# Reordered waits and products in the feed-forward layers, and a head norm whose sums over tiles move to GpSimd

### Which function is being tuned?

```
for i in range(2):
    x = x + 0.5 * swiglu(rmsnorm(x, norm_ffn1[i]), ffn1_w_in[i], ffn1_w_out[i])
    h = rmsnorm(x, norm_mix[i])
    m = gated linear attention (i = 0)  or  mixer_retention(h, ...) (i = 1)
    x = x + m
    x = x + 0.5 * swiglu(rmsnorm(x, norm_ffn2[i]), ffn2_w_in[i], ffn2_w_out[i])
    x = x + sigmoid(rmsnorm(x) @ ple_w_gate[i]) * (p[i] @ ple_w_proj[i])

def headnorm(x, g):          # x: one head of retention, 512 features a token
    mu = mean(x); xc = x - mu
    return xc * rsqrt(mean(xc * xc) + eps) * g
```

### Which lines change?

In the feed-forward layers: (1) step 3, where the first out unit of part 0 enters after an in unit (`opens`), product 7 of old goes ahead of product 1 of new on PE; (2) the wait for `taken` at step 0 moves from ahead of product 1 to ahead of product 2; (3) the tail's units 0 and 1 do their blocks 0 to 2 first, one after the other, and then block 3 of each; (4) on DVE, `add_half` of product 1 of a new out unit comes ahead of `second_sum` of old (at steps 13 and 23, where old is an in unit, `second_sum` is between them; at step 3 the old order stays; elsewhere there is nothing between them).

In retention: POOL adds the four output tiles (three additions of 128x576 into `rtp`, `output_sum`, behind the DMAs of q = 1), and `mean` is two matmuls; ACT's squares go to four buffers with no wait on PE, POOL adds them (three additions, `square_sum`, behind the loads of the next head's tables and ahead of its query rotation), and `variance` is two matmuls, at (9, 3), in the last head after unit 4.

```diff
+def opens(units, c):
+    return 0 < c < len(units) and units[c].kind == "out" and units[c].part == 0 and units[c - 1].kind == "in"
+for c_ in range(N_UNITS):
+    if opens(ffn_units(0, 0), c_):
+        PE_ORDER[c_ - 1, 7], PE_ORDER[c_, 1] = PE_ORDER[c_, 1], PE_ORDER[c_ - 1, 7]
...
+    rsquares = [sq[:, 0, :], sq[:, 1, :], sqsum[:, :], rms[:, :]]
...
             def mean():
-                pe.wait_ge(S("ro_out"), count("ro_out", R(5, 5)))
                 pe.wait_ge(S("rstate_out"), count("rstate_out", R(2, 2)))
-                for vb in range(4):
-                    for a in range(2):
-                        last = nc.tensor.matmul(ps[:, 4 + a, 0:TH], lhsT=ones[:, :],
-                                                rhs=ro[:, vb, a * TH:(a + 1) * TH],
-                                                start=(vb == 0), stop=(vb == 3))
+                pe.wait_ge(S("ro_sum"), count("ro_sum", R(3, 6)))
+                for a in range(2):
+                    last = nc.tensor.matmul(ps[:, 4 + a, 0:TH], lhsT=ones[:, :], rhs=rtp[:, a * TH:(a + 1) * TH],
+                                            start=True, stop=True)
                 last.then_inc(S("rmean"), 1)
-            def variance(vb):
-                if vb == 0:
-                    pe.wait_ge(S("rcent"), count("rcent", R(4, 4)))
-                pe.wait_ge(S("rsq"), count("rsq", R(vb + 1, 4)))
+            def variance():
+                pe.wait_ge(S("rcent"), count("rcent", R(4, 4)))
+                pe.wait_ge(S("ro_sum"), count("ro_sum", R(6, 6)))
                 for a in range(2):
-                    last = nc.tensor.matmul(ps[:, 4 + a, 0:TH], lhsT=ones[:, :], rhs=sq[:, vb % 2, a * TH:(a + 1) * TH],
-                                            start=(vb == 0), stop=(vb == 3))
-                last.then_inc(S("rvar" if vb == 3 else "rsq_read"), 1)
+                    last = nc.tensor.matmul(ps[:, 4 + a, 0:TH], lhsT=ones[:, :],
+                                            rhs=rsquares[0][:, a * TH:(a + 1) * TH], start=True, stop=True)
+                last.then_inc(S("rvar"), 1)
...
-                (8, 0): [lambda: new_states(3, 1)], (8, 1): [mean], (9, 0): [lambda: variance(0)],
-                (9, 1): [lambda: variance(1)], (9, 2): [lambda: variance(2)], (9, 3): [lambda: variance(3)],
+                (8, 0): [lambda: new_states(3, 1)], (8, 1): [mean], (9, 3): [variance],
...
-                    0: [lambda: new_states(3, 1)], 1: [mean], 3: [lambda: variance(0), lambda: variance(1)],
-                    4: [lambda: variance(2), lambda: variance(3)]})
+                    0: [lambda: new_states(3, 1)], 1: [mean], 4: [variance]})
...
                     new, old, _, _ = stage(units, c)
-                    if c == 0:
-                        for k in range(2):
-                            pe.wait_ge(S(f"taken{(u + k).mod(2)}"), count(f"taken{(u + k).mod(2)}", (u + k).div(2)))
-                    if new:
+                    if new and not opens(units, c):
                         first_products(new, units)
                     if old:
                         pair_product(old, 7, "out6", old.v + 1, later_blocks(old, units, 5))
+                    if new and opens(units, c):
+                        first_products(new, units)
                     if new:
                         second_products(new, units)
...
+                    if c == 0:
+                        for k in range(2):
+                            pe.wait_ge(S(f"taken{(u + k).mod(2)}"), count(f"taken{(u + k).mod(2)}", (u + k).div(2)))
                     if new:
                         pair_product(new, 2, "out2", new.v, later_blocks(new, units, 4))
-                for m in range(NB):
-                    unit(n + m // 2, u + m, lambda r, k: plain[r][:, k, :], TAIL, w0=TAIL * (m % 2),
-                         before=(lambda k: pe.wait_ge(S("hid_low"), count("hid_low", j0 + k + 1))) if m == 0 else None)
+                hidden = lambda k: pe.wait_ge(S("hid_low"), count("hid_low", j0 + k + 1))
+                for ks in (range(TAIL - 1), (TAIL - 1,)):
+                    for m in range(2):
+                        unit(n, u + m, lambda r, k: plain[r][:, k, :], TAIL, w0=TAIL * m, before=hidden, ks=ks)
+                for m in range(2, NB):
+                    unit(n + m // 2, u + m, lambda r, k: plain[r][:, k, :], TAIL, w0=TAIL * (m % 2))
...
                 act.wait_ge(S("rcent"), count("rcent", R(vb + 1, 4)))
-                if vb >= 2:
-                    act.wait_ge(S("rsq_read"), count("rsq_read", R(vb - 1, 3)))
-                nc.scalar.activation(sq[:, vb % 2, :], ro[:, vb, :], ACT.Square).then_inc(S("rsq"), 1)
+                nc.scalar.activation(rsquares[vb], ro[:, vb, :], ACT.Square).then_inc(S("rsq"), 1)
...
+                if new and new.kind == "out" and not closes(old) and not opens(units, c):
+                    add_half(new, 1, 0, 1)
                 if old and closes(older):
                     second_sum(old)
                 if new:
-                    if new.kind == "out" and not closes(old):
+                    if opens(units, c):
                         add_half(new, 1, 0, 1)
                     low(new, 2)
...
+            def output_sum():
+                pool.wait_ge(S("ro_out"), count("ro_out", R(5, 5)))
+                nc.gpsimd.tensor_tensor(rtp[:, :], ro[:, 0, :], ro[:, 1, :], ALU.add).then_inc(S("ro_sum"), 1)
+                for vb in (2, 3):
+                    pool.wait_ge(S("ro_sum"), count("ro_sum", R(vb - 1, 6)))
+                    nc.gpsimd.tensor_tensor(rtp[:, :], rtp[:, :], ro[:, vb, :], ALU.add).then_inc(S("ro_sum"), 1)
+            def square_sum():
+                for k, (a, b, squares) in enumerate(((0, 1, 2), (2, 3, 4), (0, 2, 4))):
+                    pool.wait_ge(S("rsq"), count("rsq", R(squares, 4)))
+                    if k == 2:
+                        pool.wait_ge(S("ro_sum"), count("ro_sum", R(5, 6)))
+                    nc.gpsimd.tensor_tensor(rsquares[a], rsquares[a], rsquares[b], ALU.add).then_inc(S("ro_sum"), 1)
...
                 if q == 1:
                     store_prompt()
+                    output_sum()
             if not last_head:
                 for b in range(4):
                     next_states(b)
             if not last_head:
                 load_tables(i + 1)
+            square_sum()
             if not last_head:
                 rotate(u + 8, lambda k, per: R(k + per, per), rz, rq, 1, 1, "rot_q1")
```

### What did one profiled run look like?

One profiled execution on the slowest core, in us unless ns is written; L12 is line 12 of the kernel. 1 busy time (PEld: TensorE's weight loads), 2 busy tenths in 40 slices (PEclk: granted clock), 3 DMA queues, 4 the chain that ended last, 5 costly groups with the idle time before them and its releaser, 6 DMA issues.

```text
span 2733.4 us, 51631 instructions
## 1 busy us (share of the span) xinstructions
PE 2652.7 (97%) x19134; PEld 2525.8 (92%) x19134; DVE 1781.4 (65%) x2803; ACT 1336.6 (49%) x2376; POOL 1382.5 (51%) x1493
## 2 busy tenths in 40 slices
PE   8999999999899999999999999999999999999997
PEld 7999999988889999999999999797888799999996
DVE  7887866654448787757878865352535257787865
ACT  6565554332246566555665653232222236565553
POOL 4777743442226778713777754030302125777732
PEclk9999999999999999999999999999999999999998
DMA  4323322221122333232233334242333332323331
GB/s 133 90 88 103 94 93 79 64 79 56 40 70 77 102 90 95 89 102 70 80 102 95 86 104 149 102 143 86 125 103 133 115 101 71 100 85 105 91 100 53
DMA packets 109049, 255.78 MB, mean 94 GB/s; under 512 B 12496, under 2 KB 37216, under 8 KB 108800
## 3 DMA queue, kind: packets, MB, share of 16 engines
q1 hardware_dynamic: 96192, 206.73, 24.6%
q0 software_dynamic: 12608, 45.75, 4.6%
HBM read 227.65 MB, written 24.77 MB: 92 GB/s over the span
## 4 chain that ended last, share of the span: by engine, by line
PE 64%; DVE 5%; ACT 3%; issue 2%; DVEq 0%; ACTq 0%; POOL 0%
PE ps L1035 30%; PE ps L586 13%; PE ps L608 12%; PE ps L890 1%; ACT wh L1163 1%; PE ps L954 1%; PE ps L898 1%; DVE wl L1739 1%; DVE ff_x_low L1960 1%; PE ps L875 1%; PE ps L974 1%; DVE ff_hidden_sums L2084 1%; PE ps L964 1%; PE ps L918 1%; DVE ff_x_sums L1952 0%
## 5 line engine op out<-in xcount | busy, mean ns | idle before, releaser
L1981 DVE TENSOR_TENSOR wl<-ps,wh 128x512 fp32r<-128x512 f32 (+1 forms) x480 | 303.2, 632 | 133.8 <-POOL wh L2704 64.5
L1739 DVE TENSOR_TENSOR wl<-raw,wh 128x1024 fp32r<-128x1024 f32 x168 | 228.8, 1362 | 212.2 <-ACT wh L1163 207.0
L1163 ACT ACTIVATE wh<-raw 128x1024 fp32r<-128x1024 f32 x169 | 178.4, 1056 | 337.2 <-PE ps L608 168.5
L1035 PE MATMUL ps<-ff_x_low,wh 128*128 128x288 f32 x1152 | 339.9, 295 | 0.0
L1035 PE MATMUL ps<-ff_x_high,wl 128*128 128x288 f32 x1152 | 339.1, 294 | 0.0
L1035 PE MATMUL ps<-ff_x_high,wh 128*128 128x288 f32 x1152 | 338.9, 294 | 0.0
L1339 ACT ACTIVATE ps<-ff_w_sums 128x512 f32<-128x512 f32 (+1 forms) x352 | 190.9, 551 | 262.9 <-POOL ff_w_sums L2728 262.1
L608 PE MATMUL ps<-xh,wh 128*128 128x288 f32 x1248 | 297.3, 320 | 15.5 <-DVE wl L1739 11.2
L608 PE MATMUL ps<-xh,wl 128*128 128x288 f32 x1248 | 270.1, 298 | 0.0
L608 PE MATMUL ps<-xl,wh 128*128 128x288 f32 x1248 | 268.7, 297 | 0.0
L1981 DVE TENSOR_TENSOR ff_more_low<-ps,ff_more_high 128x512 fp32r<-128x512 f32 (+1 forms) x348 | 218.8, 629 | 75.3 <-POOL ff_more_high L2704 58.3
(11 more groups left out here) (386 smaller groups left out, 7350.8 us busy)
## 6 DMA issues: line engine op xcount, KB each, us to landing
raw<-in_w SPq DMA_DIRECT2D x169, 512.0 KB, 3.6
raw<-in_w SPq DMA_DIRECT2D x288, 256.0 KB, 2.6
raw<-in_w SPq DMA_DIRECT2D x192, 192.0 KB, 2.4
rS<-in_s_ret POOLq DMA_DIRECT2D x28, 512.0 KB, 6.6
out_ret_s<-rS POOLq DMA_DIRECT2D x28, 512.0 KB, 3.9
x<-in_xT SPq DMA_DIRECT2D x8, 288.0 KB, 6.0
out_yT<-x SPq DMA_DIRECT2D x8, 288.0 KB, 2.5
S<-in_s_hgrn POOLq DMA_DIRECT2D x4, 512.0 KB, 3.8
```

The costliest lines, as they stand in the source:

```text
L1035: last = nc.tensor.matmul(bank(w, q), lhsT=slot(w, q, wt)[:, t], rhs=rhs, start=(k == 0 and (wt, r) == (0, 0) and q in (1, 5, 2)), stop=(k ...
L1163: nc.scalar.activation(wh[:, n.mod(2), :], raw[:, r, :], ACT.Copy).then_inc(S("hi_made"), 1)
L1739: nc.vector.tensor_tensor(wl[:, n.mod(2), :], raw[:, n.mod(NRAW), :], wh[:, n.mod(2), :], ALU.subtract)\
L1981: nc.vector.tensor_tensor(slot(w, q, 1)[:, c], src[:, c], slot(w, q, 0)[:, c], ALU.subtract)\
```

### How fast was the old version?

| | us |
|---|---|
| runs | 2738.07, 2738.96, 2739.45 (median 2738.96) |
| the profiled execution | 2735.27 |
| its span, first to last instruction | 2733.4 |
| PE busy in the span | 2652.7 (97%) |
| mean granted clock of PE | 0.991 of full speed |

### What did the forecast say?

PE bounds the kernel, busy in 97% of the span. Retention 24.0 - 6.6 - 2.7 = 14.7 us plus feed-forward 5.8 gives 20.5 us off 2738.96: 2718 us, range 2706 to 2729.

### Faster or slower?

New time over old: 0.9929, so faster.

| | before | after |
|---|---|---|
| median of four runs, us | 2738.52 | 2720.62 |
| lowest to highest | 2734.56 to 2739.45 | 2718.14 to 2722.59 |
| the profiled execution, us | 2735.27 | 2721.3 |
| its span | 2733.4 | 2719.5 |

The ratio is 0.9929, with a 95% interval of 0.9917 to 0.9942: faster, by 0.0071 x 2738.5 = 19.4 us (the two medians are 17.9 apart). The forecast was 2718, 20.5 us less, with a range of 2706 to 2729. So time and direction came out as forecast. The terms of the sum did not all: that the total came out so near is in part luck, since misses of opposite sign cancel. That is what the experiments are about.

A forecast was written before the change was run, and what follows sets the result against it.

The forecast's parts named there:

- The work that goes: Retention's mean and variance on PE: removed matmuls save 23.2 us, an old wait for ACT's square 0.8; together 24.0.
- The mean's sums are hidden: Retention's mean: POOL's three additions end near 1765.4, PE asks at 1774.40; cost nothing.
- The variance's stall: PE at the variance, three heads: waits for POOL's sums, which take turns with DVE's gated; 2.2 us each, 6.6 together.
- What follows the variance: Behind the variance, three heads: POOL's rotation and low parts come later; costs 0.9 us a head, 2.7 together.
- Rival (b): Behind the variance: the new stall lowers PE's clock, 3.4 us lost; 2722 for one head, 2729 for three; chance 0.17.
- Rival (a): Variance: POOL isn't held up, stall 0.3, no later cost; 2710 (0.13), or 2700 if feed-forward waits go whole (0.06).
- (c): Between the variance and the low parts POOL becomes the bound; 13.7 us slower, 2753; chance 0.03.
- (d): Waits only change their names and the stall eats the work saved; gain under 5 us, 2736; chance 0.05.
- add_half: Feed-forward steps 13 and 23: DVE's earlier add_half brings PE one DVE slot, 0.36 us each, 2.9 in four layers.
- The swap at step 3: Feed-forward step 3: product 7 earlier on PE gains 0, since DVE is behind; bounds 0 to 0.8.
- taken: Feed-forward step 0: moving the wait gains 0.2 us a layer, 0.8 in four; PE then waits for low weights.
- The tail: Feed-forward tail: 0.83 wait for the low part goes, about 0.3 for unit 0's bank comes; gain 2.1 us, four layers.

The follow-up runs named there:

- ret_only: The change's retention edits alone, feed-forward layers as in the kernel before; 0.9950 of before (0.9938 to 0.9962).
- gated_after_sums: The whole change, but DVE starts its four gated instructions only when POOL's three sums of the squares have ended; 0.9915 of before.
- var_later: The whole change, but in the first three heads PE takes the variance two quarters (24 matmuls, 3.2 us) later; 0.9898 of before.
- ffn_only: The change's feed-forward edits alone, retention as in the kernel before; 0.9977 of before (0.9968 to 0.9985).
- swap_tail_undone: The whole change, but PE's order at step 3 and in the tail's units 0 and 1 as before; feed-forward 2.8 us, retention 16.3 us shorter than before.

### Why was the prediction right, point by point?

**The work that goes** was right: 23.2 us of matmuls and 0.8 of old idle time. In `ret_only`, 13.5 measured + 5.9 of stalls + 3 x 1.6 of slow clock is 24.2.

**The mean's sums are hidden:** right, with the durations of the forecast (1.41, and 2.91 for two), and 11.5 us for four heads against 11.6.

**The variance's stall** was right in place, size and cause: 1.97 in three heads against 2.2 taken and 1.8 to 2.6 in bounds, 5.9 us against 6.6. `gated_after_sums` shows the cause: with `gated` out of the way the same three sums take 1.41 to 1.43 each. The Trainium skill's rule (SBUF — State Buffer, "SBUF: two separate sides"), that one instruction holds the shared port pair until it ends, agrees with these rows. The order of the turns, which the forecast took as a toss-up, shows in the second and third `gated` of after, taken singly:

```profile
1782.58 1.99 DVE L2387 SCALAR_TENSOR_TENSOR ro<-ro,small,rg 128x576 f32<-128x576 f32 x1
1784.49 1.98 DVE L2387 SCALAR_TENSOR_TENSOR ro<-ro,small,rg 128x576 f32<-128x576 f32 x1
```

They end at 1784.57 and 1786.47, 0.61 after POOL's first and second sum each (1783.96, 1785.86). So the two engines alternate, and DVE had the first turn (1781.85 against 1781.91). For that case the forecast gave a stall of 2.6. It was 1.97 because a turn of DVE lengthened a sum by 0.3 to 0.6 us (2.05, 1.94 and 1.73 against 1.41) and not by 0.75: the size of a turn was wrong, and the middle value of 2.2 hid it.

**What follows the variance** failed. The step said 0.9 a head; in after nothing was lost there, PE's wait for `rv` ahead of the projection is 0.22, as it was 0.23 before. The likely reason is that the stall and the slow clock had put PE back by as much. Where they went, waits came: 1.83 a head in `gated_after_sums`, 1.18 in `var_later`. But each of these kernels also puts something back itself (`gated`, or the variance), so how much of these waits the step's own mechanism would give isn't shown. Such a term belonged to the rival without a stall and not to the forecast with one: a PE that is already late hides it.

**Rival (b), the slow clock,** is the other failure. It got 0.17 and was set against the forecast; in fact both happened in all three heads of after. Its price was twice too high: 3.4 lost a head was worked out from 6.8 us at half clock, and the stretches here last 3.4 us, so 1.67 is lost. The missing knock-on (2.7), the smaller stall (0.7) and the slow clock (-5.0) make -1.6 together; 14.7 became 13.0. The total was right by luck, because errors of opposite sign met. "PE is otherwise busy around the variance" was no argument against (b).

**Rival (a)** fell by the stall, **(c)** by POOL's idle time: in after its rotation ended at 1793.5 and its low parts began at 1798.85, after 5.36 us idle. **(d)** fell by the total.

**Feed-forward.** 5.8 us forecast, 6.0 measured (6.3 in `ffn_only`), of which about 0.3 is the third layer's slow stretch. Here too two misses cancel. `add_half`: 0.71 to 0.35, 2.9 us as forecast. The swap at step 3: 0, as forecast, and for the reason given; a change of DVE's order did remove that wait. `taken`: 0.8 was forecast, nothing measured; the wait of 0.88 for `wl` that took its place is longer than the forecast's 0.7. The tail: 2.1 was forecast, 2.7 measured by the waits, about 0.2 more by the stages. Its term was mis-sized at the wait for unit 0's bank, which is 0.15 and not 0.3:

```profile
379.32 0.43 PE L619 MATMUL ps<-ff_tail_high,wl 128*128 128x288 f32 x2
379.89 0.51 PE L597 MATMUL ps<-ff_tail_high,wh 128*128 128x288 f32 x2
```

The second of the pair at 379.32 ends at 379.75, and PE goes on 0.14 later.

### What carries over to other kernels?

Before moving work from a busy PE to an idle POOL, look at what DVE does at that moment: with four two-input instructions ready on DVE, POOL's additions took 1.7 to 2.05 us instead of 1.41, and the consumer close behind them waited. The sums of the mean, far from their consumer, gave 11.5 us; the same sums close to theirs gave 1.5, and moving the consumer by 12 to 24 matmuls gave most of the rest, for a change of one line.

A wait for an engine that works through a backlog gets shorter when that engine's order changes: two moves in DVE's list gave 8.8 us. Reordering the waiting engine helps only where it puts more work ahead of the wait. In the tail 18 matmuls were put ahead and gave 2.7 us; for the variance 24 were, and the stall went. At steps 3 and 0 PE has the same matmuls as before ahead of the instruction that DVE releases last, and the reordering gave nothing. And when a stall is removed, count what the waiting engine's lateness had been hiding.

### What did the hardware show?

A PE stall of 1.95 to 1.97 us was followed by a stretch at the 1.2 GHz level in 14 of the 18 heads that had it, and the stall of 0.27 to 0.51 in none of 12. The same program in the same place did it in one, two or three of its heads, for instance here (`swap_tail_undone`, windows behind its three stalls):

```profile
1791.20:1794.60 3.40, 3.40 (x26) 3.29 (x25) 2.23 (x2) 2.71 (x3) 3.40 (x2) 1.00 0.11 22
1940.00:1943.40 3.40, 3.40 (x26) 3.30 (x25) 2.22 (x3) 2.71 (x3) 3.40 (x2) 1.00 0.17 17
2088.80:2092.20 3.40, 3.40 (x17) 3.29 (x16) 2.22 (x2) 2.71 (x3) 3.40 (x2) 0.59 0.10 11
```

A stall of this size thus costs itself and, more often than not, 1.6 us more. What decides it stays open: the engine's work ahead of the stall is the same in all of them. The stretches do not begin at a fixed distance from the stall. In after the clock falls inside these three windows of 0.1 us (its mean in the window gives the place: 1788.55, 1938.74, 2088.92):

```profile
1788.50:1788.60 0.10, 0.10 (x2) 0.10 (x1) 0.10 (x1) 0.00 (x0) 0.10 (x1) 0.76 0.00 0
1938.70:1938.80 0.10, 0.10 (x2) 0.08 (x1) 0.10 (x2) 0.05 (x1) 0.10 (x1) 0.69 0.00 0
2088.90:2089.00 0.10, 0.10 (x1) 0.06 (x1) 0.10 (x1) 0.10 (x1) 0.10 (x1) 0.62 0.13 52
```

The stalls end at 1787.88, 1938.27 and 2088.69, so the clock falls 0.67, 0.47 and 0.23 us later. The falls are 150.19 and 150.18 apart, the ends of the stalls 150.39 and 150.42. The Trainium skill says (TensorE: Matmul & The Clock Gate, "Part 1: The HAM clock gate") that the gate watches in a rhythm of its own that doesn't start with the kernel, and falls that keep their own distance agree with that. Whether the place of a stall in that rhythm decides if a slow stretch follows was not tested: no run here set out to vary it.
